# Expert weights loaded by pair and contraction half, later clearing of row buffers, and other filler products in the routing of a two-layer mixer and MoE encoder

### What is the reference?

```python
def encoder_trunk(x, ...):
    for l in range(DEPTH):                      # DEPTH = 2
        x = x + token_mixers(rms_norm(x, ln_mix[l]), ...)
        x = x + hier_moe(rms_norm(x, ln_ffn[l]), ...)
    return rms_norm(x, ln_final)

def hier_moe(h, ...):                           # 4 groups x 8 experts, top-1 group, top-2 experts in it
    g_logits = xf @ w_gr + b_gr
    e_in = (xf @ w_er + b_er).reshape(T, N_GROUPS, EPG)[arange(T), argmax(g_logits)]
    top_v, top_i = lax.top_k(e_in, TOP_K)
    gate = grp_w * softmax(top_v)
    # for every expert e, over the tokens that chose it:
    #   y = (silu(x @ w_gate[e]) * (x @ w_up[e])) @ w_down[e]      1024 -> 256 -> 1024
    # out[token] += gate * y
```

### Which lines change?

Gate/up weights lie in HBM by pair and by half of the contraction (the halves k 0 to 3 and 4 to 7, each 2 MB with both experts), down weights by pair. A half's place is loaded again as soon as the products of that half have read it (the new semaphore half_ps), and a gate/up product waits for its halves one by one. Three places are used in the order 1, 0, 2, so that pair 3 follows pair 0 and pair 4 follows pair 1. Loads ahead of the stage have the same bytes in another order. GpSimd clears the gather buffers inside the loop, after first_ready, and the buffers for rows fetched back after the first gathers; the clearing at the end of the loop and ScalarE's wait for it are gone. The fillers were 3 of 512 columns after the last logits and 1 after the ranks; they become 3 of 256 before the last half of the logits, 14 of 256 after it, and 2 of 256 after the ranks. In pairs 0 to 5 the hidden transposes come before the second half of the row transposes.

```diff
-        slot = [ring[:, 0:SLOT], ring[:, SLOT:], slots23[:, 0:SLOT], slots23[:, SLOT:]]
+        whole = ring, slots23
+        gate_up_w = [[b[:, h * 4096:(h + 1) * 4096] for h in range(2)] for b in whole] + [[arena[:, at:at + 4096] for at in (hT_at, soft_at)]]
+        down_w = [b[:, 8192:12288] for b in whole]
...
-        WARM = (3, 1)
+        WARM = (3, 14, 2)
         ROUTING_ROW = 4096
-        GATE_UP_AFTER = {0: 4, 1: 3}
+        GATE_UP_AT = [(1, 0, 2)[r % 3] if r <= NS else r % 2 for r in range(PAIRS)]
+        GATE_UP_AFTER = {r: min(n for n in range(r + 1, PAIRS) if GATE_UP_AT[n] == GATE_UP_AT[r]) for r in range(PAIRS) if GATE_UP_AT[r] in GATE_UP_AT[r + 1:]}
+
+        def gate_up_loads(r, h):
+
+            loads = [32 if (n, h) == (0, 1) else 16 for n in range(PAIRS) if GATE_UP_AT[n] == GATE_UP_AT[r]]
+            return sum(loads), sum(loads[:1 + sum(GATE_UP_AT[n] == GATE_UP_AT[r] for n in range(r))])
+
         UNITS = 8 * (GROUPS - G0)
-        FETCH_AT = [NS + j if NS + 2 * C < PAIRS else NS + j // 2 * 2 for j in range(2 * C)]
+        FETCH_AT = [NS + (j if NS + 2 * C < PAIRS else j // 2) for j in range(2 * C)]
...
-                def load_gate_up(e, b, row_bytes=None):
-                    dst = slot[b][:, 0:4096] if b < 4 else extra[b - 4]
-                    src = w_gate_up[bass.ds(l, 1), bass.ds(e, 1)].rearrange("a b p n -> (a b p) n")
-                    sp.dma_start(dst, src, max_dma_last_dim=row_bytes).then_inc(gate_up_in[b], 16)
-
-                def load_down(e, b, row_bytes=None):
-                    src = w_down[bass.ds(l, 1), bass.ds(e, 1)].rearrange("a b p n -> (a b p) n")
-                    sp.dma_start(slot[b][:, 4096:6144], src, max_dma_last_dim=row_bytes).then_inc(down_in[b], 16)
-
-                def gate_up_of(r, row_bytes=None):
-                    for e in range(2):
-                        load_gate_up(2 * r + e, 4 + e if r == 2 else 2 * (r % 2) + e, row_bytes)
-
-                def down_of(r, row_bytes=None):
-                    for e in range(2):
-                        load_down(2 * r + e, 2 * (r % 2) + e, row_bytes)
-
+                def load_gate_up(r, h, row_bytes=None, experts=slice(0, 2)):
+                    b, cols = GATE_UP_AT[r], slice(2048 * experts.start, 2048 * experts.stop)
+                    src = w_gate_up[bass.ds(l, 1), r:r + 1, h:h + 1].rearrange("a b c p n -> (a b c p) n")
+                    sp.dma_start(gate_up_w[b][h][:, cols], src[:, cols], max_dma_last_dim=row_bytes).then_inc(gate_up_in[b][h], 16)
+
+                def load_down(r, row_bytes=None):
+                    src = w_down[bass.ds(l, 1), r:r + 1].rearrange("a b p n -> (a b p) n")
+                    sp.dma_start(down_w[r % 2], src, max_dma_last_dim=row_bytes).then_inc(down_in[r % 2], 16)
+
+                FIRST, SECOND = slice(0, 1), slice(1, 2)
                 sp.wait_ge(merge_ps, l * KD + KD - 1)
                 sp.nop(nofuse=True)
-                load_gate_up(0, 0)
-                load_down(0, 0)
+                load_gate_up(1, 0)
 
                 sp.wait_ge(merge_ps, l * KD + KD)
                 sp.nop(nofuse=True)
                 load_out(2)
                 load_out(3)
                 load_gate_up(1, 1)
-                load_gate_up(2, 2)
-                load_down(2, 2)
+                load_gate_up(0, 0)
+                load_gate_up(0, 1, None, FIRST)
 
                 sp.wait_ge(out_ps, l * 8 + 4)
                 sp.nop(nofuse=True)
-                load_down(1, 1)
+                load_down(0)
 
                 sp.wait_ge(out_ps, l * 8 + 8)
                 sp.nop(nofuse=True)
-                load_gate_up(3, 3, ROUTING_ROW)
-                load_down(3, 3, ROUTING_ROW)
+                load_gate_up(0, 1, ROUTING_ROW, SECOND)
+                load_down(1, ROUTING_ROW)
                 sp.wait_ge(router_ps, l * C + C)
                 sp.nop(nofuse=True)
-                load_gate_up(5, 5, ROUTING_ROW)
+                load_gate_up(2, 0, ROUTING_ROW)
                 sp.wait_ge(rows_out, (l + 1) * (16 * C))
                 sp.nop(nofuse=True)
                 sp.wait_ge(xs_ps, sp.snap(passes_before) * (2 * PAIRS) + 2)
                 sp.nop(nofuse=True)
-                load_gate_up(4, 4, ROUTING_ROW)
+                load_gate_up(2, 1, ROUTING_ROW)
...
-                        nxt = GATE_UP_AFTER.get(r, r + 2)
-                        if r != 2 and nxt < PAIRS:
+                        if r in GATE_UP_AFTER:
+                            sp.wait_ge(half_ps, seen * PAIRS + (r + 1))
+                            sp.nop(nofuse=True)
+                            load_gate_up(GATE_UP_AFTER[r], 0)
                             sp.wait_ge(gate_up_ps, seen * (2 * PAIRS) + (2 * r + 4))
                             sp.nop(nofuse=True)
-                            gate_up_of(nxt)
+                            load_gate_up(GATE_UP_AFTER[r], 1)
                         if r + 2 < PAIRS:
                             sp.wait_ge(y_ps, seen * (4 * PAIRS) + (4 * r + 8))
                             sp.nop(nofuse=True)
-                            down_of(r + 2)
+                            load_down(r + 2)
...
-                pool.wait_ge(out_ps, l * 8 + 8)
-                pool.nop(nofuse=True)
-                for b in range(4):
-                    pool.memset(xrows[:, b, :], 0.0)
-                pool.drain()
                 pool.wait_ge(excess_ready, l + 1)
...
+                    pool.wait_ge(first_ready, seen + (l + 1))
+                    pool.nop(nofuse=True)
+                    for b in range(2):
+                        pool.memset(xrows[:, b, :], 0.0)
+                    pool.drain()
                     pool.wait_ge(table_done, seen + 1)
...
-                            pool.wait_ge(back_zero, seen * (2 * C - 2) + (j - 1))
-                            pool.nop(nofuse=True)
+                        pool.wait_ge(back_zero, seen * (2 * C) + (j + 1))
+                        pool.nop(nofuse=True)
...
+                    for k in range(2):
+                        pool.memset(back[:, k, :], 0.0).then_inc(back_zero, 1)
...
-                    pool.wait_ge(back_done, seen * (2 * C) + 2 * C)
-                    pool.nop(nofuse=True)
-                    for k in range(2):
-                        pool.memset(back[:, k, :], 0.0)
-                    for b in range(2):
-                        pool.wait_ge(xs_ps, seen * (2 * PAIRS) + (2 * (PAIRS - 2 + b) + 2))
-                        pool.nop(nofuse=True)
-                        pool.memset(xrows[:, b, :], 0.0)
-                    pool.drain().then_inc(rows_clear, 1)
...
-                    act.wait_ge(rows_clear, act.snap(passes_before))
...
+                def warm(times, n):
+                    for _ in range(times):
+                        mm(bank[5][:, 0:n], ident, cst[:, 0:n], True, True)
...
+                warm(WARM[0], 256)
                 route_chunk(C - 1, 1).then_inc(router_ps, 1)
 
-                def warm(times, n):
-                    for _ in range(times):
-                        mm(bank[5][:, 0:n], ident, cst[:, 0:n], True, True)
-
-                warm(WARM[0], 512)
+                warm(WARM[1], 256)
                 pe.wait_ge(tri_ones_ready, l + 1)
                 pe.wait_ge(picks_ready, l * C + C)
                 for c in range(C):
@@ -1694,7 +1689,7 @@
                 for c in range(1, C):
                     m = mm(bank[7][:, c * NE:C * NE], tri_ones[:, P:2 * P], picks[:, 0:(C - c) * NE], False, c == C - 1)
                 m.then_inc(ranks_ps, 1)
-                warm(WARM[1], 512)
+                warm(WARM[2], 256)
...
-                    i, n = r // 2, r % 2
-                    at = 4 if r == 2 else 2 * n
-                    loads, before = (1, 0) if r == 2 else (GROUPS, i) if n else (GROUPS - 1, max(i - 1, 0))
-                    for e in range(2):
-                        pe.wait_ge(gate_up_in[at + e], seen * (16 * loads) + (16 * before + 16))
-
                     for k in range(KD):
                         if k % 4 == 0:
+                            loads, upto = gate_up_loads(r, k // 4)
+                            pe.wait_ge(gate_up_in[GATE_UP_AT[r]][k // 4], seen * loads + upto)
                             pe.wait_ge(xs_done[k // 4], seen * PAIRS + (r + 1))
+                        w = gate_up_w[GATE_UP_AT[r]][k // 4].rearrange("p (e m k f) -> p e k m f", e=2, m=2, k=4)
                         for e in range(2):
-                            w = (extra[e] if r == 2 else slot[2 * n + e][:, 0:4096]).rearrange("p (m k f) -> p k m f", m=2, k=KD)
-                            m = mm(bank[2][e * BLK:(e + 1) * BLK, :], xsT[:, n, k, e * BLK:(e + 1) * BLK], w[:, k], k == 0, k == KD - 1)
+                            m = mm(bank[2][e * BLK:(e + 1) * BLK, :], xsT[:, r % 2, k, e * BLK:(e + 1) * BLK], w[:, e, k % 4], k == 0, k == KD - 1)
                             if k == KD - 1:
                                 m.then_inc(gate_up_ps, 1)
```

(38 more changed lines are left out.)

### What did one profiled run look like?

How to read it: one execution, slowest core, us unless ns; L and a number is a source line. 1 busy time by engine, 2 the same in 40 slices (tenths; PEclk the granted TensorE clock), 3 DMA queues, 4 the chain that set the end, 5 groups by cost and what they waited for, 6 DMA issues and landing times.

```text
span 1270.2 us, 16042 instructions
## 1 busy us (share of the span) xinstructions
PE 1207.5 (95%) x5866; PEld 803.8 (63%) x5866; DVE 543.7 (43%) x916; ACT 417.2 (33%) x878; POOL 295.4 (23%) x340
## 2 busy tenths in 40 slices
PE   5999999999989899999999999999999999899996
PEld 5976777888875334444588677688888633344443
DVE  3446444442462124544464554434443511354435
ACT  3426752321332222222252477422222322222222
POOL 4465630000011222221323656100000122222110
PEclk9999999999999999999999999999999999999998
DMA  9501055334648999999912100423363699999991
GB/s 305 183 5 50 1 183 158 80 89 138 265 169 314 389 422 421 422 422 424 371 40 93 51 1 1 135 83 98 100 245 153 241 407 410 423 421 422 422 380 69
DMA packets 107968, 285.91 MB, mean 225 GB/s; under 512 B 14469, under 2 KB 76421, under 8 KB 92465
## 3 DMA queue, kind: packets, MB, share of 16 engines
q1 hardware_dynamic: 97024, 262.15, 53.8%
q0 software_dynamic: 9568, 17.99, 4.0%
q10 hardware_dynamic: 1296, 4.72, 1.0%
HBM read 290.01 MB, written 16.79 MB: 242 GB/s over the span
## 4 chain that ended last, share of the span: by engine, by line
PE 71%; DMA 19%; DVE 4%; ACT 2%; issue 1%; DVEq 1%; POOL 1%; ACTq 1%; SPq 0%; POOLq 0%
PE bank L1431 67%; DMA arena<-w_gate_up 12%; DMA ring<-w_gate_up 5%; PE bank L1578 2%; PE bank L1716 1%; DMA ring<-w_in 1%; PE bank L1640 1%; DVE small L1186 1%; ACTq L938 1%; DVE w_chunk_low L1055 1%; ACT arena L931 0%; DVE arena L1182 0%; ACT w_chunk_high L799 0%; PE bank L1495 0%; DVEq L1337 0%
## 5 line engine op out<-in xcount | busy, mean ns | idle before, releaser
L1431 PE MATMUL bank<-arena 128*64 128x512 f32 (+5 forms) x1506 | 310.2, 499 | 17.1 <-DMA arena<-w_gate_up 8.5
L1431 PEld LDWEIGHTS bank<-arena 128*64 128x64 f32 (+2 forms) x1506 | 144.5, 153 | 163.4 <-issue 141.3
L1431 PE MATMUL bank<-ring,arena 128*64 128x512 f32 (+1 forms) x736 | 172.0, 596 | 9.4 <-DMA ring<-w_gate_up 6.0
L1431 PEld LDWEIGHTS bank<-ring,arena 128*64 128x64 f32 (+1 forms) x736 | 55.2, 139 | 112.8 <-issue 110.9
L1370 DVE TENSOR_TENSOR arena<-arena,bank 128x256 f32<-128x256 f32 x32 | 13.5, 421 | 231.7 <-ACT arena L990 231.7
L1431 PE MATMUL bank<-hT_gate_low,w_chunk_high 128*128 128x512 f32 x256 | 101.6, 397 | 1.5 <-issue 1.2
L1431 PE MATMUL bank<-hT_gate_high,w_chunk_high 128*128 128x512 f32 x256 | 101.1, 395 | 0.0
L1431 PE MATMUL bank<-hT_gate_high,w_chunk_low 128*128 128x512 f32 x256 | 101.1, 395 | 0.0
L1431 PE MATMUL bank<-y_parts,chosen 128*128 128x512 f32 x384 | 99.2, 403 | 0.3
L990 ACT ACTIVATE arena<-bank 128x256 f32<-128x256 f32 x32 | 12.3, 384 | 215.0 <-PE bank L1431 215.0
L1055 DVE TENSOR_TENSOR w_chunk_low<-ring,w_chunk_high 128x3072 fp32r<-128x3072 f32 x14 | 47.0, 3358 | 81.3 <-ACT w_chunk_high L799 81.3
(11 more groups left out here) (245 smaller groups left out, 2113.4 us busy)
## 6 DMA issues: line engine op xcount, KB each, us to landing
arena<-w_gate_up SPq DMA_DIRECT2D x36, 2048.0 KB, 19.0
ring<-w_gate_up SPq DMA_DIRECT2D x28, 2048.0 KB, 19.4
ring<-w_down SPq DMA_DIRECT2D x32, 1024.0 KB, 18.4
arena<-w_down SPq DMA_DIRECT2D x32, 1024.0 KB, 19.3
ring<-w_in SPq DMA_DIRECT2D x34, 512.0 KB, 6.3
arena<-w_out SPq DMA_DIRECT2D x8, 1024.0 KB, 6.2
ring<-w_in SPq DMA_DIRECT2D x4, 1024.0 KB, 12.9
ring<-w_oa SPq DMA_DIRECT2D x16, 256.0 KB, 2.8
```

The source lines that it names most:

```text
L1431: return pe.matmul(out, lhsT, rhs, start=first, stop=last)
```

### How fast was the old version?

| | us |
|---|---|
| median of 3 runs | 1272.25 (1271.23 to 1272.45) |
| the profiled execution's own time | 1272.01 |
| its span | 1270.2 |
| TensorE (PE) busy | 1207.5 (95%) |
| VectorE, ScalarE, GpSimd busy | 543.7, 417.2, 295.4 |
| mean granted clock of TensorE | 0.991 |

### What happened to the run time?

The kernel needs nearly the same time, 0.20% less.

| | before | changed |
|---|---|---|
| median of 12 runs each | 1271.57 us | 1269.63 us |
| ratio of the times | | 0.9980, 95% interval 0.9972 to 0.9988 |
| span of the profiled execution | 1270.2 us | 1268.0 us |

The forecast was 1258 us. The change is faster, but by about 2 us instead of 14.

The account below looks back on a forecast made before the run. The prediction took TensorE as the expert stage's bound, with the weight stream just behind. From 1272.25 us it took 11 us for weight waits and 3 us for routing, giving 1258 us, with 1252 to 1266 us in 8 of 10 cases.

Parts of the forecast that it names:

- the fillers give back 2.4 and 1.7 us, less 1 us: 3 us: In both layers' routing, fillers keep the granted clock near 1.0; about 1 us off for fillers ending late: 3 us.
- 11 of the 14.5 us of weight waits: In both layers' expert stages, TensorE's 14.5 us of waits for gate/up weights shrink, saving 11 us.
- The reordered hidden transposes: Transposes in another order in the expert stage, counted as zero.
- loading pair 3 ahead of pair 4: In the expert stage, this order should take away the pause after the load of 412.4 us; no separate size.
- The early release of half a buffer: In the expert stage, first half released about 3.5 us earlier, second needed about 3.5 us later; part of the 11 us.
- the strongest way to the other side: Stream sets the pace, earlier releases lengthen the queue, fillers delay counts 1 to 2 us a layer: 1275 us; slower 0.06.

### Why was the prediction wrong?

**The main cause.** The prediction added up what the two expert stages (11 us) and the two routings (3 us) would save, and took the sum as the saving of the kernel. That step failed: it had no term for what layer 1 waits for when layer 0 ends earlier. The expert stages did become shorter, by 4.7 and 4.1 us, 8.8 in all. The routings gave nothing in sum, and 6.7 us were lost again at the opening of layer 1, which leaves 2.1 us. The first product of layer 1 needs w_in, the weights of the first projection, which GpSimd splits into a high and a low half once they have landed. In the kernel before, TensorE found this split done 2.5 us ahead of need. In the changed kernel TensorE was ready 5.7 us earlier, but the split ended 0.85 us later, so TensorE waited 6.5 us for it. Its granted clock fell to 0.50 (the 1.2 GHz level) behind this idle time, and twelve matmuls took 4.5 instead of 2.5 us. Letting TensorE wait for the split slice by slice, and nothing else, brought the changed kernel from 1269.63 to 1262.09 us; the same edit in the kernel before left it at 1272.41 us, ratio 1.0001. That the clock falls behind idle time agrees with the Trainium skill, "TensorE: Matmul & The Clock Gate", Part 1.

**Why the split came too late.** Two things add up. w_in is queued behind the expert weights: it was issued 5.7 us earlier, but the last down weights landed at 617.2 instead of 620.0 us and w_in at 621.6 instead of 624.5, only 2.9 us earlier. This alone uses up the lead of 2.5 us and would have made the split some 0.3 us late, by an estimate from these times. The other 3.7 us are the split itself, which took 18.6 instead of 14.8 us, and this is settled only in part. A pause of 2.39 us lies behind its first cast, put down to no engine. It stands in the traces of the changed kernel and of the five kernels made from it, where GpSimd had sat idle for 45 us or more, and in neither trace with the old clearing of buffers at the end of the loop, where it had been idle for 12.7 us; its cause is open. Besides, two operations of the split were slow beside a norm of 128 x 1024 elements on VectorE: a subtraction took 1.96 instead of 1.08 us while the norm ran from 631.10 to 632.38 us, and a cast 1.58 instead of 0.53 us while it ran from 636.53 to 637.82 us. The last subtraction took 1.85 us, as it did before (1.87). This agrees with the Trainium skill, "SBUF — State Buffer", section "SBUF: two separate sides", by which a VectorE operation with two SBUF inputs and a GpSimd operation that reads SBUF exclude each other on a shared pair of ports. No run here separated the landing, the pause and the slow operations.

**Step "the fillers give back 2.4 and 1.7 us, less 1 us: 3 us".** This failed: the routing became 1.0 us shorter in layer 0 and 1.0 us longer in layer 1. The mechanism was right: the clock stayed at 1.00 where it had been 0.52 and 0.66. But TensorE's counts of the tokens per expert wait for VectorE's picks of the experts. The fourteen fillers ended 8.5 us after the last transposes of the tokens began, and the kernel before had its picks ready 7.4 us after them, so the counts came about 1.1 us late in each layer, where 1 us for both layers had been taken off. And the slow stretch did not lie wholly on the path: behind the counts the full clock gave back 2.1 us in layer 0 but nothing in layer 1, where the slow stretch lay mostly in fillers, during which VectorE picked experts in any case. With eleven fillers the changed kernel took 1265.87 us, 3.8 less. With the fillers of the kernel before it took 1267.54 us.

**Step "11 of the 14.5 us of weight waits".** This was mis-sized: the waits fell by 5.3 us (to 9.2). That the stages still became 8.8 us shorter owes something to luck. The reordered hidden transposes, which the prediction counted as zero, gave 2.6 us as the traces show it: before, TensorE waited 3.2 us in each layer for ScalarE's copy of the hidden rows, after it 1.9 us for VectorE's product. And before, the 3.1 us wait for pair 3's weights was followed by a product of 8.48 instead of 7.13 us, 1.35 us more. These make 9.3 us, against 8.8 measured between the same transposes of pairs 1 and 15. That loading pair 3 ahead of pair 4 takes away the pause for pair 3 came true. The early release of half a buffer, on which the prediction built most, is worth nothing in the time: with both halves released at the end of the product the kernel took 1269.38 us and had the same 9.2 us of waits. What the stream gained is that it no longer ran dry: in 400 to 470 us it moved 29.79 MB instead of 28.00, and without the early release still 29.55. The order of the pairs, the waits by halves, and the new layout with both down weights of a pair in one load are what remains to explain this; they were not separated by a run. Behind that the stream runs at about 422 GB/s and sets the pace, so a load that is issued earlier only lies longer in the queue: in 470 to 620 us the gate/up loads took 26.8 us to landing (median), with both halves released at the end of the product 24.6 to 24.9.

**Step "the strongest way to the other side".** It named both halves of what happened, a saturated stream that only lengthens its queue and fillers that hold up the counts by 1 to 2 us a layer, but gave a slower kernel 6%, and a time of 1275 us. What it saw as one unlikely case was most of the loss that the fillers brought; the opening of layer 1, the largest loss, stood nowhere.

**The forecast as a whole.** With the opening freed and the fillers cut to eleven, the kernel took 1259.98 us, ratio 0.9898, within the range of 1252 to 1266 us that was given for the change. These are two edits that the change does not have, so this does not make the sum right. It shows that the saving of the stages was there and was lost at a wait that the old timing had hidden with a lead of 2.5 us.

### What carries over to other kernels?

When a stage is shortened, read at its end how far ahead of need every input of the next stage is, and how far each will move with the stage. Here the need for GpSimd's split moved by 5.7 us and its load by 2.9 us, which used up a lead of 2.5 us before the split became slower as well; a wait for all of several pieces is the place to look at first. In a saturated stream look first at gaps and at the order of the loads: here the gap before pair 3 went with the new order, while releasing half a buffer earlier gave no time. Fillers that keep the clock up must end before what TensorE waits for; size them by the duration of that wait at full clock.

### What did the runs show of the hardware?

A wait of 6.5 us cost another 2 us in the clock behind it: the granted clock was 0.50 from 640 to 644 us and back at 1.00 by 646 to 650 us, and the matmuls of 416 columns took 0.55 instead of 0.35 us. In the kernel with the altered wait a pause of 2.0 us, put down to VectorE's rows, left the clock at 1.00. In the kernel before, the pause of 3.1 us for pair 3's weights was followed by a product 1.35 us longer in layer 0, while that of 1.8 us in layer 1 was followed by one of 7.09 us.

Freeing half a buffer 3.5 us earlier in a stream at 1.0 of its share changed neither the time (1269.38 and 1269.63 us) nor the waits (9.2 us in both).
